# Keys and values of the dilation-1 and dilation-4 groups projected from the first token that a halo query reaches

**Profile.** The page is one execution under the profiler, slowest core; times in us unless marked ns, Lnnn a source line. Parts: engine busy times, 40 slices in busy tenths (PEclk is TensorE's granted clock), DMA queues, the critical chain, the costliest instruction groups (busy, mean ns, idle before and its releaser), DMA issues.

```text
span 2642.5 us, 52272 instructions; the slowest of 8 cores (2613.4 to 2642.5 us)
## 1 busy us (share of the span) xinstructions
PE 2299.7 (87%) x19243; PEld 1361.2 (52%) x19458; DVE 1039.0 (39%) x1601; ACT 1034.6 (39%) x2146; POOL 429.4 (16%) x439
## 2 busy tenths in 40 slices
PE   1569999999999999578999999976757699999997
PEld 1247676777777777433444444443434244444443
DVE  2813344546454554444321222166451652212222
ACT  1855444464554536235421332153353543212211
POOL 0000111111111111122101010054436001001100
PEclk9879999999999999689999999988878799999998
DMA  9566894444443444764564554543443315555643
GB/s 164 173 111 105 147 157 79 74 86 84 81 91 62 93 81 73 139 121 54 73 86 69 73 69 67 80 70 61 59 63 53 64 21 76 76 92 74 102 87 98
DMA packets 307716, 230.47 MB, mean 87 GB/s; under 512 B 56976, under 2 KB 282768, under 8 KB 307472
## 3 DMA queue, kind: packets, MB, share of 16 engines
q0 software_dynamic: 215536, 151.39, 42.6%
q1 hardware_dynamic: 91936, 75.74, 10.0%
HBM read 336.88 MB, written 33.02 MB: 140 GB/s over the span
## 4 chain that ended last, share of the span: by engine, by line
PE 72%; DMA 8%; issue 5%; DVE 5%; ACT 5%; SPq 4%; POOL 0%; DVEq 0%; another core or an unknown queue 0%; ACTq 0%; POOLq 0%
PE ps_b L913 22%; PE ps_b L936 11%; PE ps_b L728 10%; PE ps_b L702 9%; PE ps_b L688 6%; DMA wst<-w_mod 2%; SPq L2015 2%; DMA Kx<-ck 2%; PE ps_b L980 2%; ACT hT L1093 2%; PE ps_b L774 2%; PE ps_b L750 2%; PE ps_b L778 1%; SPq L2007 1%; DMA xstage<-xT 1%
## 5 line engine op out<-in xcount | busy, mean ns | idle before, releaser
L913 PE MATMUL ps_b<-hF,wg 128*128 128x512 bf16 x1371 | 331.2, 381 | 7.9 <-DMA wu<-w_up 3.8
L913 PE MATMUL ps_b<-hF,wu 128*128 128x512 bf16 x1372 | 331.4, 381 | 1.8
L728 PE MATMUL ps_b<-wq,hT 128*128 128x128 bf16 x4736 | 306.5, 224 | 4.3 <-ACT Vb L1143 3.3
L936 PE MATMUL ps_b<-aT,wd 128*128 128x512 bf16 x1378 | 304.7, 379 | 1.8
L1621 DVE TENSOR_TENSOR aT<-gsb,ps_b 128x512 bf16<-128x512 f32 x176 | 121.1, 688 | 461.9 <-PE ps_b L913 409.1
L728 PEld LDWEIGHTS ps_b<-wq,hT 128*128 128x128 bf16 x4736 | 293.0, 125 | 5.1 <-issue 4.5
L702 PE MATMUL ps_b<-hT,wq 128*128 128x512 bf16 (+1 forms) x1180 | 280.7, 380 | 7.3 <-ACT hT L1093 4.1
L1464 DVE TENSOR_TENSOR Pb<-Pf,Eb 128x512 bf16<-128x512 f32 x192 | 132.8, 692 | 288.6 <-ACT Pf L1152 286.9
L1282 ACT ACTIVATE gsb<-ps_b 128x512 f32<-128x512 f32 x176 | 105.1, 597 | 347.0 <-PE ps_b L913 346.8
L913 PEld LDWEIGHTS ps_b<-hF,wu 128*128 128x128 bf16 x1408 | 138.4, 98 | 168.2 <-issue 3.6
L936 PEld LDWEIGHTS ps_b<-aT,wd 128*128 128x128 bf16 x1408 | 136.4, 98 | 162.2
(11 more groups left out here) (199 smaller groups left out, 3018.8 us busy)
## 6 DMA issues: line engine op xcount, KB each, us to landing
wst<-w_mod POOLq DMA_DIRECT2D x24, 1024.0 KB, 14.7
wg<-w_gate POOLq DMA_DIRECT2D x44, 512.0 KB, 7.7
wu<-w_up POOLq DMA_DIRECT2D x44, 512.0 KB, 9.7
wd<-w_down POOLq DMA_DIRECT2D x32, 704.0 KB, 6.5
wq<-wqkv POOLq DMA_DIRECT2D x24, 768.0 KB, 8.2
xstage<-xT SPq DMA_DIRECT2D x16, 1024.0 KB, 9.6
Kx<-ck POOLq DMA_DIRECT2D x96, 128.0 KB, 4.5
Vx<-ck POOLq DMA_DIRECT2D x96, 128.0 KB, 3.7
```

The lines of the kernel that those rows point to most:

```text
L728: ins = pe.matmul(ps[:, qi * 128:(qi + 1) * 128], hT[:, k, tlo:tlo + 127 * r + 1:r], wq[b][:, k, 256:384], start=(k == 0), stop=(k == KC - 1))
L913: ins = pe.matmul(ps[:], wt[:, k, j % 2 * 128:j % 2 * 128 + 128], hcols(hF, p)[:, k, :], start=(k == 0), stop=(k == KC - 1))
L936: ins = pe.matmul(ps[:], wd[q % 2][:, j, :], aT[:, j, p % 2 * 512:p % 2 * 512 + 512], start=(j == 0), stop=(j == NJ - 1))
```

**Starting point.**

- runs (median, lowest, highest): 2641.57, 2636.07, 2642.94 us
- profiled execution: span of its slowest core: 2642.5 us
- spans of the eight cores: 2613.4 to 2642.5 us
- TensorE matmul busy: 2299.7 us, 87%
- VectorE busy: 1039.0 us, 39%
- ScalarE busy: 1034.6 us, 39%
- chain that ended last: PE 72%, DMA 8%, issue 5%, DVE 5%, ACT 5%, SPq 4%

**Computes.**

```python
DIL_GROUPS = ((128, 1), (512, 4), (2048, 16))      # window, dilation
span = window // dilation                          # 128 in each group
qb, kband, vband = to_blocks(q), with_prev(to_blocks(k)), with_prev(to_blocks(v))
logits = jnp.einsum('bnqrhd,bnkrhd->bnqrhk', qb, kband).astype(jnp.float32) * (HEAD_DIM ** -0.5)
delta = qi + span - ki
in_band = (delta >= 0) & (delta <= span)
logits = jnp.where(valid, logits + bias, NEG_INF)
lse = jax.nn.logsumexp(logits, axis=-1)
o = jnp.einsum('bnqrhk,bnkrhd->bnqrhd', jnp.exp(logits - lse[..., None]), vband)
...
w = jax.nn.softmax(jnp.stack(lses, axis=2), axis=2)
o = jnp.einsum('btghd,btgh->bthd', jnp.stack(outs, axis=2), w)
```

**Modification.** The first token that a halo query reaches is 2016 - 128 = 1888 with dilation 1 and 2016 - 512 = 1504 with dilation 4. Keys are now projected from there on. The 32 tokens from that one on form an edge block, EDGE: 32 keys in their order of tokens in KT, 32 value rows in the last block of Vb, and a 32x32 table of biases, Eh, loaded and exponentiated for each unit of these two groups. The halo step takes its current block of keys as before, and the edge block in place of the previous blocks.

```diff
+    eedge = din("eedge", [16, 32, 32])
...
-    A_K0 = (14, 2, 0)
-    K_PIECES = [pieces(A_K0[g] * 128 * GROUPS[g][1], SEQ) for g in range(3)]
+    A_K0 = (15, 3, 0)
+    K_FIRST = (1888, 1504, 0)
+    EDGE_KEYS = (1888, 0)
+    K_PIECES = [pieces(1888, 2048) + pieces(2048, SEQ), pieces(1504, 1536) + pieces(1536, SEQ), pieces(0, SEQ)]
     V_BLOCKS = [[(res, a) for res in range(GROUPS[g][1]) for a in range(A_K0[g], 32 // GROUPS[g][1])] for g in range(3)]
-    V_GROUPS = [[V_BLOCKS[g][i:i + 4] for i in range(0, len(V_BLOCKS[g]), 4)] for g in range(3)]
+    EDGE = (-1, -1)
+    V_ALL = [V_BLOCKS[g] + [EDGE] * (g < 2) for g in range(3)]
+    V_GROUPS = [[V_ALL[g][i:i + 4] for i in range(0, len(V_ALL[g]), 4)] for g in range(3)]
...  (project_v, TensorE)
+                    if (res, a) == EDGE:
+                        for k in range(KC):
+                            ins = pe.matmul(ps[0:32, qi * 128:(qi + 1) * 128], hT[:, k, K_FIRST[g]:K_FIRST[g] + 32], wq[b][:, k, 256:384],
+                                            start=(k == 0), stop=(k == KC - 1))
+                        continue
...  (scores, TensorE, halo)
-                    n, ah = 32 // r, A // 2 - 1
-                    for e in range(2 if ah >= 1 else 1):
-                        ka = ah - e
-                        for res in range(r):
-                            ins = pe.matmul(ps[:, e * 32 + res * n:e * 32 + (res + 1) * n], KTv[:, res, ka * 128:(ka + 1) * 128],
-                                            QTh[:, res, :], start=True, stop=True)
+                    n, ka = 32 // r, A // 2 - 1
+                    for res in range(r):
+                        ins = pe.matmul(ps[:, res * n:(res + 1) * n], KTv[:, res, ka * 128:(ka + 1) * 128],
+                                        QTh[:, res, :], start=True, stop=True)
+                    if g < 2:
+                        x = EDGE_KEYS[g]
+                        ins = pe.matmul(ps[0:32, 32:64], KT[u % 2][:, x:x + 32],
+                                        QT[u % 2][:, 2048:2080], start=True, stop=True)
...  (values, TensorE, halo)
-                    for res in range(r):
-                        for e in range(ne):
-                            pe.matmul(ps[:, res * n:(res + 1) * n], vb[:, vidx(g, res, ah - e), :],
-                                      pb[:, e * 32 + res * n:e * 32 + (res + 1) * n], start=(e == 0), stop=(e == ne - 1))
-                    for e in range(ne):
-                        ins = pe.matmul(ps[:, 256:288], ones_b[:], pb[:, e * 32:(e + 1) * 32], start=(e == 0), stop=(e == ne - 1))
+                    if g < 2:
+                        pe.matmul(ps[:, 0:32], vb[0:32, len(V_BLOCKS[g]), :], pb[0:32, 32:64], start=True, stop=False)
+                    for res in range(r):
+                        pe.matmul(ps[:, res * n:(res + 1) * n], vb[:, vidx(g, res, ah), :], pb[:, res * n:(res + 1) * n],
+                                  start=(g == 2), stop=(g == 2 or res == r - 1))
+                    ins = pe.matmul(ps[:, 256:288], ones_b[:], pb[:, 0:32], start=True, stop=(g == 2))
+                    if g < 2:
+                        ins = pe.matmul(ps[:, 256:288], ones_b[0:32, :], pb[0:32, 32:64], start=False, stop=True)
...  (store_v, ScalarE)
+                if grp[-1] == EDGE:
+                    ins = act.activation(Vb[u % 2][0:32, i * 4 + ng, :], mm.of(("v", u, i))[0:32, ng * 128:(ng + 1) * 128], AF.Copy)
...  (exp_scores, ScalarE)
+                if j == 8 and g < 2:
+                    ins = act.activation(Pf[bi % 2][0:32, 32:64], sc.of((u, j))[0:32, 32:64], AF.Exp)
+                ins.then_inc(*sc.act.tick((u, j)))
+                if j == 5 and g < 2:
+                    act.wait_ge(*eh_ld.at(u))
+                    act.activation(Eh[:], Eh[:], AF.Exp).then_inc(*eh_exp.tick(u))
...  (store_k, VectorE)
+                if g == 1 and p == 0:
+                    dve.tensor_copy(KT[u % 2][:, 0:32], ps[:, :n]).then_inc(*mm.dve.tick(("k", u, p)))
+                    return
...  (weigh, VectorE, halo)
+                    if g < 2:
+                        dve.wait_ge(*eh_exp.at(u))
+                        ins = dve.tensor_tensor(pb[0:32, 32:64], pf[0:32, 32:64], Eh[:], ALU.mult)
...  (SyncE, at the second step of a unit of these groups)
+            def load_edge(u):
+                slot, g = units[u]
+                if u >= 3:
+                    sp.wait_ge(*p_done.at((u - 1 if g == 0 else u - 2, 8)))
+                sp.dma_start(out=Eh[:], in_=eedge[g * 8 + slot]).then_inc(*eh_ld.tick(u))
```

More of the change, by code:

```diff
@@ L431, in emit @@
     acc = hi.alloc("acc", [128, 2, 2080], F32)
+    Eh = hi.alloc("Eh", [32, 32], F32)
     hi.off = m_n1
@@ L616, in emit @@
         ln_read = steps("ln_read")
+        eh_ld, eh_exp = steps("eh_ld", 16), steps("eh_exp")
         wg_ld, wu_ld, wd_ld = loads("wg_ld", 2), loads("wu_ld", 2), loads("wd_ld", 2)
@@ L781, in values @@
                     n, ah = 32 // r, 16 // r - 1
-                    ne = 2 if ah >= 1 else 1
+                    if g < 2:
+                        pe.matmul(ps[:, 0:32], vb[0:32, len(V_BLOCKS[g]), :], pb[0:32, 32:64], start=True, stop=False)
                     for res in range(r):
-                        for e in range(ne):
-                            pe.matmul(ps[:, res * n:(res + 1) * n], vb[:, vidx(g, res, ah - e), :],
-                                      pb[:, e * 32 + res * n:e * 32 + (res + 1) * n], start=(e == 0), stop=(e == ne - 1))
-                    for e in range(ne):
-                        ins = pe.matmul(ps[:, 256:288], ones_b[:], pb[:, e * 32:(e + 1) * 32], start=(e == 0), stop=(e == ne - 1))
+                        pe.matmul(ps[:, res * n:(res + 1) * n], vb[:, vidx(g, res, ah), :], pb[:, res * n:(res + 1) * n],
[3 more added lines that the diff above has]
+                        ins = pe.matmul(ps[:, 256:288], ones_b[0:32, :], pb[0:32, 32:64], start=False, stop=True)
                 ins.then_inc(*nd.full.tick((u, j)))
@@ L1132, in store_v @@
                 grp = V_GROUPS[g][i]
-                ng = len(grp)
+                ng = len([x for x in grp if x != EDGE])
                 ps = mm.of(("v", u, i))[:, :ng * 128].rearrange("p (q d) -> p q d", d=128)
@@ L1142, in store_v @@
                     act.activation(vst[vs % 2][:, :ng, :], ps, AF.Copy).then_inc(*vst_done.tick(vs))
-                act.activation(Vb[u % 2][:, i * 4:i * 4 + ng, :], ps, AF.Copy).then_inc(*mm.act.tick(("v", u, i)))
+                if ng:
+                    ins = act.activation(Vb[u % 2][:, i * 4:i * 4 + ng, :], ps, AF.Copy)
+                if grp[-1] == EDGE:
+                    ins = act.activation(Vb[u % 2][0:32, i * 4 + ng, :], mm.of(("v", u, i))[0:32, ng * 128:(ng + 1) * 128], AF.Copy)
+                ins.then_inc(*mm.act.tick(("v", u, i)))
             def exp_scores(u, j):
                 slot, g = units[u]
-                cols = 512 if j < 8 else (64 if g < 2 else 32)
+                cols = 512 if j < 8 else 32
                 bi = u * 9 + j
@@ L1151, in exp_scores @@
                     act.wait_ge(*p_done.at(((bi - 2) // 9, (bi - 2) % 9)))
-                act.activation(Pf[bi % 2][:, :cols], sc.of((u, j))[:, :cols], AF.Exp).then_inc(*sc.act.tick((u, j)))
+                ins = act.activation(Pf[bi % 2][:, :cols], sc.of((u, j))[:, :cols], AF.Exp)
+                if j == 8 and g < 2:
[4 more added lines that the diff above has]
+                    act.activation(Eh[:], Eh[:], AF.Exp).then_inc(*eh_exp.tick(u))
             def first_group(u, j):
@@ L1467, in weigh @@
                 else:
[L1468 to L1472, removed]
+                    n = 32 // r
+                    band = eb[:, 3, 128 - n:128].unsqueeze(1).broadcast_to([128, r, n])
+                    ins = dve.tensor_tensor(pb[:, 0:32].rearrange("p (res q) -> p res q", res=r),
+                                            pf[:, 0:32].rearrange("p (res q) -> p res q", res=r), band, ALU.mult)
+                    if g < 2:
+                        dve.wait_ge(*eh_exp.at(u))
+                        ins = dve.tensor_tensor(pb[0:32, 32:64], pf[0:32, 32:64], Eh[:], ALU.mult)
                     ins.then_inc(*p_done.tick((u, j)))
@@ L1979, in sync_program @@
                     load_bias(step[1] + 1)
+                elif step[0] == "S" and step[2] == 1 and units[step[1]][1] < 2:
+                    load_edge(step[1])
             sp.wait_ge(*mm.act.at(("s", 23)))
@@ L2125, in _pack_common @@
             sb0[:, col] = rb[0, col]
+    kk = np.arange(32)[:, None]
+    qq = np.arange(32)[None, :]
+    eh = np.full((2, 8, 32, 32), NEG, f)
+    for g in range(2):
+        r = GROUPS[g][1]
+        gap = 128 + qq % (32 // r) - kk // r
+        for h in range(8):
+            eh[g, h] = np.where((gap <= 128) & (kk % r == qq // (32 // r)), rb[_t5_bucket(np.clip(gap, 0, 128) * r), g * 8 + h], NEG)
     eb[:, :, :, 0, :] = eb[:, :, :, 2, :]
     eb[:, :, :, 3, :] = eb[:, :, :, 1, :]
```

(4 more changed lines are left out.)

**After the run.** Change in run time: -0.64%.

The changed kernel takes 2619.45 us, the median of four runs (2617.71 to 2620.0). The ratio to the kernel before is 0.9936, 95% interval 0.992 to 0.9952: 17 us less, by the interval 13 to 21; the medians differ by 22 us. The profiled execution took 2620.0 us, its span is 2618.5 us.

What follows compares the result with a forecast made beforehand. The prediction took TensorE to bound the kernel between 250 and 1050 us. Keys 12.5 and 2.9, values 12.5 and halo at most 2.2 us summed to 30 us, less 3 us for waits and thinner cover: 2615 us, range 2606 to 2628.

Steps and rivals of the forecast that it cites:

- TensorE bounds the stretch, so its time comes off the end: Between 250 and 1050 us TensorE is the bound, 99% busy after 450 us; matmul time removed there shortens the kernel.
- Keys, 12.5 + 2.9 = 15.4 us: Key projections: dilation-4 first piece 512 to 32 columns saves 12.5 us; dilation-1 piece 256 to 160 saves 2.9 us.
- Values, 192 matmuls at 0.065 us, 12.5 us: Dilation-4 value projections: 24 blocks become 20 and one edge block, 24 matmuls fewer per slot of eight, saving 12.5 us.
- The edge block costs as much as a whole one, and the halo step gets cheaper: Dilation-1 values stay at 18 blocks, the edge costing 8 whole-like matmuls; dilation-4 halo drops 6 small matmuls per slot.
- The halo step that was to save 2.2 us: Dilation-4 halo step: 48 small matmuls fewer over eight slots at 0.045 us each, at most 2.2 us saved.
- The 3 us taken off for loads and thin cover: Deduction of 3 us for waits on modulation weights, DMA 97% busy from 250 to 350 us, and thinner cover in short pieces.
- the predicted 27 us: Forecast net gain of the whole kernel: the removed matmuls' sum of 30 us less 3 us for waits and thinner cover.
- The way to the other side: two waits of 1.4 us in each of 16 units for weighted scores: Rival: short pieces and longer halo chain make TensorE wait, costing 45 us, ending at 2657 us; chance of slower 0.03.

**Why the prediction was right in its bound and direction, and missed a term.**

The cause of the measured gain: TensorE is the bound of nearly all of the attention stage, and it has less to do. Narrower key pieces are worth 14.8 us (putting them back made each of eight slots 1.85 us longer) and the dropped value blocks 15.9 us (1.99 us). The edge block takes back 13.7 us of these 30.7: the kernel as changed gains 2.13 us a slot, 17.0 us in all. Of what it takes back, 9.0 us are gaps at changes of the array's shape.

**TensorE bounds the stretch, so its time comes off the end.** Right but for one place. From 450 us on it stays 99% busy at full granted clock after the change, and the gain read between equal points of consecutive slots, 8 x 2.13 us, is the gain of the whole kernel, 0.9936 of before. The place is the dilation-4 unit's halo: there VectorE's add of the step before must free a PSUM bank, and from the value matmuls before that add to those behind it 2.05 to 2.11 us pass before the change, after it and with the edge block padded to 128 keys alike. What TensorE loses or saves in that stretch does not reach the end.

**Keys, 12.5 + 2.9 = 15.4 us.** Right: 14.8 us when they were put back alone. Pace by columns, with the small pieces at their own pace, is a good price here.

**Values, 192 matmuls at 0.065 us, 12.5 us.** Mis-sized. The removed matmuls run at 0.056 us each, not 0.065. The mean was taken over all value matmuls of the kernel, and 32 of the 74 blocks in a slot belong to dilation 16, where nothing was removed: in the kernel before, 32 of their matmuls take 2.01 us until the next group starts, 32 of the dilation-4 blocks' 1.78 us, and in the first unit, early in the kernel, 64 take 6.61 us. At 0.056 us the net 192 are worth 10.7 us. (Put back alone, the 320 whole ones cost 0.050 us each, since part of them fell into TensorE's wait at the halo.)

**The edge block costs as much as a whole one, and the halo step gets cheaper.** This step failed. The edge's matmuls use 32 columns or 32 rows of the array between matmuls that use all of it, and at each change TensorE starts the next one about 0.1 us late. With the edge widened to 128 keys, so that no shape changes, and everything else kept, the slot became 0.88 us shorter although more key columns are projected; with the same edge matmuls put between full ones one by one, the slot became 1.23 us longer, 0.088 us for each change more. Over eight slots the changes cost 9.0 us (1.12 us a slot: the 0.88 and 0.24 for the columns that the wide edge adds). That is 0.093 us for each of twelve changes in a slot; four more stand in the stretch that VectorE's add sets, and cost nothing. The halo step that was to save 2.2 us became dearer: in the last slot the dilation-4 halo's scores took 0.21 us before, from their start to the next group's, and 0.30 us after, its values 0.26 and 0.46 us.

With these put in, the sum closes: keys 14.8, values 10.7, halo 3 x 8 matmuls at 0.026 us (0.21 us for 8) 0.6, as the other 3 of each 6 that were dropped stand in VectorE's stretch, less 9.0 for changes of shape, is 17.1 us, against 17.0 measured. The 3 us taken off for loads and thin cover cannot be seen in the runs; they brought the predicted 27 us nearer to the result for a reason that was not the true one. That the measured time lay only 4 us above the forecast is in part luck: the medians of the two kernels' runs differ by 22 us, while the ratio of their runs and the slots give 17, which is 10 less than the 27 forecast.

**The way to the other side: two waits of 1.4 us in each of 16 units for weighted scores.** It did not come. From 250 to 1080 us two such waits stand in the trace, 2.6 us in all. The short wait for VectorE at the dilation-4 halo, 0.4 us in each of the third to eighth slots of the kernel before, was in neither the forecast nor this rival.

**What to carry to other kernels.**

A block cut down to fewer rows or columns of the array saves nothing on TensorE by being narrow, and costs about 0.1 us at each change to and from full matmuls: pad a small block that stands among full ones (here the padded edge was 7 us faster), or put the narrow ones behind one another. Look first whether another engine sets the stretch that a saving or a loss stands in: four of sixteen changes of shape were free here, because VectorE's add set the time there. Price a removed matmul at the pace of its own unit and form, not at the mean of a line that mixes forms or strides. Where an inner stretch repeats with its engine full, the distance between equal points of its rounds resolves a few hundredths of a microsecond, when times of whole runs differ by several.

**What the hardware showed that was not expected.**

- A change between 128*128 and 128*32 matmuls costs 0.10 us from start to start (0.16 us against 0.056), in both directions; 32*128 among full ones is followed by the same gap, 0.11 to 0.12 us. Read from the slot, a change costs 0.088 to 0.093 us where TensorE has no wait that hides it.
- Within its run the 128*32 matmul is no quicker than a full one: eight take 0.62 us, eight full ones 0.61.
- A short wait can leave the list of waits although the time that it stood for is still spent: the wait at the dilation-4 halo is listed six times before the change and with the padded edge, and not in the changed kernel, while the time from the values before it to the values behind it, 2.05 to 2.11 us, is the same in all three.
- The busy time of a group of single matmuls says little: the halo's groups added to some 28 us both with and without changes of shape, while the slots differed by 0.88 us.
